# Query slots ahead of the compression slots, and the slot over u behind both

**Profiler page.** The page is one execution under the profiler, slowest core; times in us unless marked ns, Lnnn a source line. Parts: engine busy times, 40 slices in busy tenths (PEclk is TensorE's granted clock), DMA queues, the critical chain, the costliest instruction groups (busy, mean ns, idle before and its releaser), DMA issues.

```text
span 631.6 us, 8766 instructions; the slowest of 8 cores (624.1 to 631.6 us)
## 1 busy us (share of the span) xinstructions
PE 450.7 (71%) x3824; PEld 233.7 (37%) x3824; DVE 165.3 (26%) x275; ACT 116.5 (18%) x205; POOL 112.3 (18%) x173
## 2 busy tenths in 40 slices
PE   2999989998796698656656655666656665566555
PEld 2999979797365353312211111222211100000000
DVE  3877759999471421000000000000000000000000
ACT  4836663353212332000000000000000100000000
POOL 4799986830011000000000000000000000000000
PEclk9999988899997798955575555555565655555566
DMA  8999939989999999999999999999999999999992
GB/s 226 348 328 328 331 129 290 340 298 316 321 298 350 346 345 342 338 326 348 343 348 341 341 327 332 345 347 341 330 342 341 342 344 344 336 335 343 340 341 106
DMA packets 31375, 203.04 MB, mean 321 GB/s; under 512 B 3665, under 2 KB 5649, under 8 KB 7912
## 3 DMA queue, kind: packets, MB, share of 16 engines
q1 hardware_dynamic: 30392, 201.29, 94.6%
q0 software_dynamic: 256, 0.56, 0.4%
q10 hardware_dynamic: 688, 0.62, 0.3%
HBM read 201.61 MB, written 0.85 MB: 321 GB/s over the span
## 4 chain that ended last, share of the span: by engine, by line
DMA 59%; PE 17%; POOL 8%; DVE 7%; issue 4%; ACT 3%; SPq 1%; DVEq 0%; POOLq 0%; ACTq 0%
DMA ring<-stream 59%; PE ps L1318 17%; POOL tmp L476 3%; POOL ang L476 2%; DVE low L966 2%; DVE part L966 1%; POOL w_t L476 1%; DVE bu L966 1%; ACT up L683 1%; PE ps L1321 1%; POOL rows_f L476 1%; POOL pow_in L476 1%; DVE bu L1250 1%; DVE agg L1092 1%; SPq L405 0%
## 5 line engine op out<-in xcount | busy, mean ns | idle before, releaser
L1318 PE MATMUL ps<-ring,h_t 128*32 128x256 f32 x1408 | 151.2, 580 | 90.1 <-DMA ring<-stream 88.7
L1318 PE MATMUL ps<-ring,ff_t 128*32 128x512 f32 (+1 forms) x360 | 82.1, 1005 | 52.0 <-DMA ring<-stream 52.0
L1318 PEld LDWEIGHTS ps<-ring,h_t 128*32 128x32 f32 x1408 | 51.0, 149 | 184.3 <-DMA ring<-stream 127.2
L1318 PE MATMUL ps<-h_parts,w_hi 128*128 128x256 f32 x512 | 71.6, 294 | 0.2 <-ACT w_hi L683 0.2
L1318 PEld LDWEIGHTS ps<-h_parts,w_hi 128*128 128x128 f32 x512 | 67.6, 201 | 3.8 <-ACT w_hi L683 1.6
L966 DVE TENSOR_TENSOR ff<-ps,sg 128x128 f32<-128x128 f32 x11 | 3.2, 292 | 242.5 <-ACT sg L954 242.5
L966 DVE TENSOR_TENSOR low<-ring,w_hi 128x1024 fp32r<-128x1024 f32 x39 | 54.3, 1397 | 8.6 <-ACT w_hi L683 7.9
L1318 PEld LDWEIGHTS ps<-ring,ff_t 128*32 128x32 f32 x360 | 9.3, 137 | 124.1 <-DMA ring<-stream 90.8
L683 ACT ACTIVATE w_hi<-ring 128x1024 fp32r<-128x1024 f32 x40 | 41.3, 1052 | 36.0 <-PE ps L1318 33.6
L954 ACT ACTIVATE sg<-ps 128x128 f32<-128x128 f32 x11 | 3.1, 278 | 238.8 <-PE ps L1318 238.8
L1318 PE MATMUL ps<-h_parts,low 128*128 128x256 f32 x256 | 37.1, 288 | 2.0 <-DVE low L966 2.0
(11 more groups left out here) (219 smaller groups left out, 384.1 us busy)
## 6 DMA issues: line engine op xcount, KB each, us to landing
ring<-stream SPq DMA_DIRECT2D x183, 1024.0 KB, 32.6
ring<-stream SPq DMA_DIRECT2D x6, 512.0 KB, 11.7
xt<-xt SPq DMA_DIRECT2D x4, 512.0 KB, 10.3
b_sb<-b SPq DMA_DIRECT2D x4, 512.0 KB, 8.8
bias_copies<-bias_sb ACTq DMA_DIRECT2D x1, 576.0 KB, 17.5
c_sb<-c SPq DMA_DIRECT2D x1, 512.0 KB, 14.2
bt<-bias_copies POOLq DMA_DIRECT2D x4, 128.0 KB, 9.4
gate_w<-gatew SPq DMA_DIRECT2D x1, 384.0 KB, 7.7
```

Source lines behind the costliest of these rows:

```text
L1318: return nc.tensor.matmul(o, a, b, start=start, stop=stop)
```

**Old kernel.**

| what | before |
|---|---|
| median of 3 runs | 635.58 us |
| span of the profiled execution, slowest core | 631.6 us |
| spans of the 8 cores | 624.1 to 631.6 us |
| PE, DVE, ACT, POOL busy, share of the span | 71%, 26%, 18%, 18% |
| read from HBM | 201.61 MB, 321 GB/s over the span |
| weight slots issued whole | 183, of 1 MB |

**Task.**

```python
def reference(x, ...):                      # x (1, 256, 2048), float32, one layer
    h = rms_norm(x, attn_norm)
    proj = h @ w_in
    u, q, kc, vc, ks_, vs_, kw, vw, gates = jnp.split(proj, IN_SPLITS, axis=-1)
    y_ssm = s5_glu(u, ...)                  # diagonal scan over the tokens, then a gated linear unit
    y_nsa = nsa_mixer(q, kc, vc, ks_, vs_, kw, vw, gates, ...)   # compressed, selected and window attention
    x = x + jnp.concatenate([y_ssm, y_nsa], axis=-1) @ w_out
    h = rms_norm(x, ffn_norm)
    x = x + (jax.nn.silu(h @ w_gate) * (h @ w_up)) @ w_down
    return rms_norm(x, final_norm)
```

**Modification.** The order of the slots changes: four query slots stand first behind u, the other four between the first two compression slots, the last two compression slots behind them. The queries are summed in PSUM bank 3 in place of bank 2, so the tiles of u leave bank 3 free. The buffer over u joins the ring behind the last query slot (it was behind the second compression slot), and with the shift it holds a slot of `glu`, the 28th, in place of the last query slot, the 20th. ScalarE takes the query result out and TensorE turns it earlier in their lists. Small loads (`b`, `c`, `bglu`) are tied to other slots.

```diff
-STREAM += [("cmp", 0), ("cmp", 1), ("q", 0), ("q", 1), ("cmp", 2), ("q", 2), ("q", 3), ("cmp", 3), ("q", 4), ("q", 5)]
-STREAM += [("q", 6), ("q", 7), ("key", 0), ("key", 1), ("v", 0), ("v", 1), ("key", 2), ("v", 2)]
+STREAM += [("q", n) for n in range(4)] + [("cmp", 0), ("q", 4), ("q", 5), ("cmp", 1), ("q", 6), ("q", 7), ("cmp", 2), ("cmp", 3)]
+STREAM += [("key", 0), ("key", 1), ("v", 0), ("v", 1), ("key", 2), ("v", 2)]
...
+U_BANK = (0, 1, 2, 4, 0, 1, 0, 2)
+Q_BANK = 3
...
-FREED = {("u", 3): [(8, None), (9, None)], ("u", 5): [(11, "x")], ("cmp", 1): [(10, "u")],
-         ("q", 3): [(12, "rows")], ("key", 0): [(20, "blocks")], ...
+FREED = {("u", 3): [(8, None), (9, None)], ("u", 5): [(11, "x")], ("q", 7): [(10, "u")],
+         ("cmp", 2): [(12, "rows")], ("key", 0): [(20, "blocks")], ...
...
-                if i == place("cmp", 1):          # sync: load_b(1), load_b(2)
+                if i == place("q", 1):
-                if i == place("q", 2):            # sync: load_b(3)
+                if i == place("q", 4):
-                if i == place("glu", 3):          # sync: c_sb
+                if i == place("glu", 5):
-                if i == place("glu", 6):          # sync: bglu
+                if i == place("key", 3):
...
+            act.wait_ge(whole_used, used(place("q", 7)))
+            act.wait_ge(rcol_done, 2)
+            copy(q_sb[:], ps[:, Q_BANK, 0:SEQ], scale=rcol[:, 3:4]).then_inc(q_done, 1)
             own_inputs(0)
             own_inputs(1)
             weights_block(1)
             hi(23)
-            weights_block(2)
-            act.wait_ge(whole_used, used(place("q", 7)))
-            act.wait_ge(rcol_done, 2)
-            copy(q_sb[:], ps[:, 2, 0:SEQ], scale=rcol[:, 3:4]).then_inc(q_done, 1)
-            hi(24)
             act.wait_ge(qt_ps, 1)
...
             last.then_inc(qt_done, 1)
+            weights_block(2)
+            hi(24)
             hi(25)
...
             tile(7)
+            for n in range(4):
+                queries(n)
             quarter("cmp", 0, 0)
+            queries(4)
+            queries(5)
             quarter("cmp", 1, 0)
-            queries(0)
-            queries(1)
-            quarter("cmp", 2, 0, (0,))
+            queries(6)
+            queries(7)
             states(0)
             states(1)
-            quarter("cmp", 2, 0, (1,))
-            queries(2)
-            queries(3)
+            turn_queries()
+            quarter("cmp", 2, 0)
             states(2)
             states(3)
             quarter("cmp", 3, 0)
-            for n in range(4, 8):
-                queries(n)
             states(4)
             states(5)
-            turn_queries()
             quarter("key", 0, 2)
```

More of the change, by code:

```diff
@@ L85 @@
 LAST_TAKE = {0: place("u", 0), 2: place("cmp", 1), 3: place("glu", 7), 19: place("out", 15), 20: place("glu", 6)}
-FREED = {("u", 3): [(8, None), (9, None)], ("u", 5): [(11, "x")], ("cmp", 1): [(10, "u")],
-         ("q", 3): [(12, "rows")], ("key", 0): [(20, "blocks")], ("key", 1): [(0, "weights")], ("key", 2): [(19, "rotation")], ("v", 0): [(14, ("input", 0))],
+FREED = {("u", 3): [(8, None), (9, None)], ("u", 5): [(11, "x")], ("q", 7): [(10, "u")],
+         ("cmp", 2): [(12, "rows")], ("key", 0): [(20, "blocks")], ("key", 1): [(0, "weights")], ("key", 2): [(19, "rotation")], ("v", 0): [(14, ("input", 0))],
          ("v", 1): [(15, ("input", 1))], ("v", 2): [(16, ("input", 2))],
@@ L872, in _ @@
                     last = copy(q_t[64 * b:64 * b + 64, :, h2_::2, :].rearrange("p g r t -> p r g t"),
-                                ps[64 * h2_:64 * h2_ + 64, 2, 2 * P:4 * P].rearrange(
+                                ps[64 * h2_:64 * h2_ + 64, Q_BANK, 2 * P:4 * P].rearrange(
                                     "p (r g b t) -> p r g b t", r=2, g=2, b=2)[:, :, :, b, :])
             last.then_inc(qt_done, 1)
+            weights_block(2)
+            hi(24)
             hi(25)
@@ L1039, in keep @@
                 dve.wait_ge(half_used, 3 + i if i < 2 else 2 * (i + 1))
-                tt(u_t[:, i, :], ps[:, i % 4, 0:SEQ], rstd[:], ALU.mult).then_inc(proj_done, 1)
+                tt(u_t[:, i, :], ps[:, U_BANK[i], 0:SEQ], rstd[:], ALU.mult).then_inc(proj_done, 1)
             def keep_pair(to, kind, bank):
@@ L1336, in half @@
                 i, hf = n // 2, n % 2
-                if hf == 0 and i >= 4:
-                    pe.wait_ge(proj_done, i - 3)
+                if hf == 0 and U_BANK[i] in U_BANK[:i]:
+                    pe.wait_ge(proj_done, max(j for j in range(i) if U_BANK[j] == U_BANK[i]) + 1)
                 pe.wait_ge(hi_done, n + 1)
                 hi_w, lo_w = (w.rearrange("p (k c) -> p k c", c=P) for w in (w_hi[:, n % 3], low_of(n)))
-                o = ps[:, i % 4, 0:SEQ]
+                o = ps[:, U_BANK[i], 0:SEQ]
                 for kk_ in range(8):
@@ L1373, in turn_queries @@
                 for r in range(2):
-                    last = flip(ps[:, 2, P * (2 + r):P * (3 + r)], q_sb[:, P * r:P * (r + 1)])
+                    last = flip(ps[:, Q_BANK, P * (2 + r):P * (3 + r)], q_sb[:, P * r:P * (r + 1)])
                 last.then_inc(qt_ps, 1)
@@ L1379, in clear, with quarter @@
                 mm(ps[:, bank, :], zeros[:], h_parts[:, 0, 0, 0:2].rearrange("p k s -> p (k s)"), stop=False)
-            def quarter(kind, i, bank, halves=(0, 1)):
+            def quarter(kind, i, bank):
                 if i == 0:
                     pe.wait_ge(zeros_done, 1)
-                    pe.wait_ge(proj_done, 6 if kind == "cmp" else UT)
-                for hf in halves:
+                    pe.wait_ge(proj_done, 7 if kind == "cmp" else UT)
+                for hf in range(2):
                     n = 2 * SPLIT.index(place(kind, i)) + hf
@@ L1390, in quarter @@
                         if i == 0 and hf == 0 and t % 2 == 0:
-                            if kind == "key" and t == 0:
+                            if kind == "key" and t == 2:
                                 pe.wait_ge(qt_done, 1)
@@ L1444, in queries @@
                     pe.wait_ge(xo_done, 1)
-                    pe.wait_ge(proj_done, 7)
-                own_tile(place("q", n), ps[:, 2, 0:SEQ], [xg_own[:, 2 * n + b, :] for b in range(2)], 2, SEQ,
+                own_tile(place("q", n), ps[:, Q_BANK, 0:SEQ], [xg_own[:, 2 * n + b, :] for b in range(2)], 2, SEQ,
                          n == 0, n == 7)
@@ L1468, in factors @@
                     pe.wait_ge(bias_done, 1)
+                    pe.wait_ge(proj_done, U_BANK.index(4) + 1)
                 if n >= 2:
```

**Estimate beforehand.** From about 250 us the chain of waits is almost only weight slots arriving, so earlier DMA idle time sets the end: 8.8 us less about 6 given back gains 2.8 us, giving 632.8 us, range 629.5 to 636.0.

**Effect.** About level: a run takes 0.45% more time than it did.

The changed kernel takes 638.43 us, the median of 5 runs (637.52 to 639.28), against 635.58 us before (now the median of 5 runs, 634.97 to 637.26): ratio 1.0045, 95% interval 1.0026 to 1.0063. It is slower, by some 2.9 us, where 632.8 us was forecast.

What follows compares the result with a forecast made beforehand.

Steps and rivals of the forecast that it cites:

- The first hole closes, up to 8.8 us: DMA between 80 and 90 us, 0.12 busy while the issuing queue waits for copies out of u: closes, gaining up to 8.8 us.
- Most of it is given back: Slots 31 to 34 still wait for key slots 0 and 1; a new hole opens before 31 and 33, about 6 us.
- 8.8 less 6: The forecast's sum: 8.8 us from the closed DMA hole less about 6 us given back, a gain of 2.8 us.
- The change leaves that start where it is: The VectorE and TensorE chain to key slot 1's use still begins with the first states at 88.81 us.
- the strongest way to the other side: Cmp slots land later, ScalarE's conversions of cmp 1 and 2 delay copies out of u; state chain 2 us later, about 637.5 us.
- Shorter by the queries that no longer stand in it: The state chain on VectorE and TensorE shortens without the queries; part of an estimated 3 us.
- A clock that may stay up: TensorE's clock in the state chain: 32 matmuls took 7.03 us, later 3.81 us; part of the estimated 3 us shortening.

**Why the prediction was wrong.**

The main cause: the end of the kernel follows the moment when the first key slot has been used, not the arrival of the slots ahead of it, and the change made that moment 4.0 us later, from 127.3 to 131.3 us in the mean of the cores. The 32nd weight slot needs that buffer, and every slot behind it waits too. Two things made it late: ScalarE and VectorE wait, in front of the copies out of u, for compression slots that land later; and TensorE, without the queries between its waits, falls to its low clock. With the copies put first in the two lists and 54 useless matmuls in TensorE's waits, the kernel's ratio to the one before went from 1.0045 to 0.9984 and the key slot was used at 126.6 us.

That nothing behind the key slot changed can be read from the traces. The time from the use of the key slot to the last instruction, in the mean of the eight cores, was 500.7, 500.9, 500.9 and 501.0 us in four variants of the changed kernel on one chip, with the idle stretch of the DMA put back and without it, and 509.5 and 509.7 us in two variants on a slower chip (the kernel before takes 633.04 us on the first and 641.38 us on the other). (It was 501.7 us before and 503.2 us with the change, in one profile each.)

Point by point:

- **"The first hole closes, up to 8.8 us."** It closed: the DMA share from 80 to 90 us went from 0.12 to 1.00.
- **"Most of it is given back", because a new hole opens where the queue waits for the key slots.** The mechanism was right. (The prediction counts these slots from 0: its slot 31 is the 32nd.) The size was off: 6 us were forecast, but the mean idle time from 120 to 150 us grew by 13.1 us (1.8 to 14.9 us), more than the first hole had held. With the wait for u put back into the changed kernel, 7.5 us of idle time returned to the early stretch and the ratio stayed (1.0039 against 1.0045, on different chips). So no gain from closing the hole shows, and the sum "8.8 less 6" had only one term that counted: how far the key slot moves. Its 2.8 us were thus a forecast that this chain of engines gets 3 us shorter, and it came 4.0 us later.
- **"The change leaves that start where it is", at 88.81 us.** This is the step that failed. The state chain started at 91.8 us in the mean, 2.7 us later than before, and state block 4 still 1.7 us later (116.3 us after 114.6 us). The conversion of compression slot 1, which used to start at 70.7 us in the mean, waited for the slot until 75.6 us. The same reordering of the stream that brought the queries forward put this slot six places back, and in an engine's fixed list everything behind it waits as well. The prediction named this as the strongest way to the other side, with 2 us and 637.5 us; it is what happened, at 2.7 us, and 638.43 us was measured. It gave no reason for leaving this out of its sum. There was some room: on the slowest core before, the last copies waited 2.32 us for GpSimd's clearing, until 80.61 us, and that wait took up about half of the 4.9 us by which the conversion came later. There was also a second bar to an early start: TensorE now has all eight query slots ahead of the first state block and was at work on them until 90.51 us on that core; with the copies ended at 87.8 us the first block still started at 90.1 us in the mean. The Trainium skill ("DMA: Bandwidth & Descriptors", section "Anatomy of one DMA — SWDGE (gpsimd) path") says of DMA engines that they don't wait on semaphores and that such a wait happens at the issuing sequencer before the transfer is dispatched. The slots here are issued by SyncE, and the trace agrees: the queue issued nothing for the 15.4 us of its wait for the key slot, and the DMA was 0.21 busy from 120 to 130 us.
- **"Shorter by the queries that no longer stand in it."** The queries were not what the chain waited for. VectorE is busy for 9.58 of 10 us between 110 and 120 us in both kernels, and TensorE waits for its sums. Taking the queries out only left TensorE idle, for 3.07 us ahead of state block 4 on the slowest core.
- **"A clock that may stay up."** The sign was wrong. The 7.03 us that it went by are those of one core: on five of the eight the 32 matmuls of the first states took 3.8 us already. With the change they took 3.77 us on the slowest core, but 5.5 us in the mean, after 4.9 us. And between 110 and 120 us TensorE was busy for 5.08 us on the slowest core, after 8.51 us before, the granted clock of that stretch fell from 0.98 to 0.68 (from 0.92 to 0.80 in the mean of the cores), and state block 4 took 3.69 us in place of 2.02 us. The four query slots had kept the clock at 2.4 GHz while TensorE waited for VectorE. The Trainium skill ("TensorE: Matmul & The Clock Gate", section "Part 1: The HAM clock gate") says that the array is at half rate by default and that activity releases it. The traces agree: 40 matmuls added in the waits brought block 4 to 1.99 us on all eight cores and the ratio from 1.0045 to 1.0024.

How the 4.0 us of the key slot divide can be read in the mean of the cores. State block 4 started 1.7 us later (114.6 to 116.3 us), and from there to the use of the key slot it took 15.0 us in place of 12.8 us. The copies put first brought block 4 back to 114.8 us and left the rest as long as it was, 15.2 us; filling the waits as well brought that down to 12.1 us.

What stays open is how the time divides. The filling is the better shown: added to two kernels on the chip of each, it took 2.0 us off both times (40 matmuls, 635.93 to 633.93 us; 54 matmuls, 642.90 to 640.86 us). For the late copies there is only the kernel with the copies put first, at 1.0027, whose interval overlaps that of the change, and a pair on different chips (1.0024 with the filling alone, 0.9984 with the copies first and 14 matmuls more). Putting compression slot 1 two places earlier gave 1.0046; that edit moved the wait to compression slot 2 and tells little. The changed kernel was not timed again beside its variants.

**What to carry to other kernels.**

Before an idle stretch of a saturated DMA is counted as gain, find the next buffer that the queue must wait for and ask when the compute chain frees it: if that moment does not come earlier, the idle stretch only moves. When slots are reordered, list for every engine what it has in its fixed order behind the slots that now land later. And work that stands where an engine would wait for another may cost nothing there; taking it away dropped TensorE to its low clock here and made the chain longer. Read a clock on all cores before you put a price on it.

**What the runs showed of the hardware.**

- Useless work made the kernel faster: 40 matmuls of 128x256, about 5 us of TensorE, took it from 635.93 to 633.93 us when added to the kernel with compression slot 1 moved; 54 took it from 642.90 to 640.86 us in the kernel with the copies first. With 40, a wait of 2.00 us ahead of state block 5 was left on the slowest core, and its 16 matmuls took 3.68 us; with 14 more in that wait they took 1.99 us on all eight cores.
- In one execution the eight cores get the low clock in different stretches: before the change the 32 matmuls of the first states took 3.77 or 3.78 us on five cores and 6.42 to 7.03 us on cores 0, 2 and 5.
- The kernel before took 633.04 us on one chip and 641.38 us on another. In the variants on the first chip the DMA moved 338 to 341 GB/s from 250 to 600 us, busy throughout, on the second 335 to 337 GB/s. Differences of half a per cent can only be read within one chip.
